# Projections moved into the waits of a long-convolution stage, and its inverse transform done in one pass: one layer of a retention, Hyena and mixture-of-experts encoder

## The chip, the cores and the metric

One NeuronCore of a Trainium2 chip runs the whole layer. The metric is device time in microseconds, the median of three runs. All five engines have their own instruction streams: TensorE (PE), VectorE (DVE), ScalarE (ACT), GpSimd (POOL) and SyncE (SP, which issues nearly all DMAs). They meet only at semaphores.

## The reference, cut to what matters

```python
h = concat(meta_tokens, x)                        # T = 528 tokens, 1024 features
proj = rms_norm(h) @ w_in                         # q, k, v, g_ret, u_hy, gate_a, gate_b
o = bidir_retention(rotary(q), rotary(k), v, ...)
y_a = (silu(g_ret) * head_rms_norm(o)) @ w_ret_out
x0, x1, vh = split(short_conv_centred(u_hy))      # 3 taps, 3 x 1024 channels
h_f, h_b = hyena_filters(T, ...)                  # sin MLP of 3 layers, 64 wide, then w4 and a window
z = x1 * vh
y_b = (x0 * (bidir_fftconv(z, h_f, h_b) + z * hy_skip)) @ w_hy_out
h = h + (sigmoid(gate_a) * y_a + sigmoid(gate_b) * y_b) @ w_o
h = h + expert_choice_moe(rms_norm(h))            # 16 experts, 66 rows each, d_ff 2048
return rms_norm(h)[16:]
```

`bidir_fftconv` transforms z and the filters, multiplies the spectra and transforms back. The kernel does all three transforms as matmuls with cosine and sine tables.

## The kernel before, in words

**Numbers.** float32 operands are split into two float16 parts, high and low, and each product is three float16 matmuls. A weight chunk (1024x256 of float32, 1 MB) comes in by DMA (`raw`). `raw_hi` on ACT casts the high part, `raw_lo` on DVE makes the low part. A PE job that uses chunk c waits for both. Three chunks are in flight.

**Jobs and PSUM.** All PE work up to the experts is a list of jobs (`job_list`). A job owns one of four PSUM slots of two banks each. `begin` makes PE wait until the slot's previous job has been read, by the semaphore and count that the list names for it, and `end` marks the job done (`tile_done`). The order of work is written out by hand in each engine's stream, and each stream is executed strictly in its order.

**The jobs around the change.** The 1024 channels of the convolution are done in two halves (`hf`), each 512 channels in four groups of 128 (`i`).
- `U(hf, part, i)` is a projection: 48 matmuls of 128x128 by 272 or 256 columns. Part 0 and part 1 are the factors of z, part 2 is x0. ACT evacuates it twice (`u_evac`), DVE applies the taps (`conv`).
- `H(l)`, l = 0 to 2, is a layer of the filter MLP: four small matmuls, then five dependent steps and an argument on DVE (`filt_arg`), then a sine on ACT (`sine`). DVE also folds the two halves of w4 (two instructions on 128x1024) and makes its low part (`w4l`), and ACT its high part (`w4h`). The low part of the last hidden layer (`hps` in DVE) is the last input of `FL`.
- `FL(hf, k)`: the filter at 128 time steps. DVE multiplies by the window, ACT and POOL split it into float16 parts; the last rows (k = 4) are split on ACT and DVE.
- `G(hf, g)` and `GM(hf)`: spectrum of the filter. ACT and DVE evacuate it (`fold`).
- `ZT(hf, k)`: z transposed; ACT and DVE split it (`z_low`).
- `Z(hf, f)`: spectrum of z at the f-th group of frequencies, five groups, the third of 16 rows. DVE multiplies it with the filter's spectrum (`spectrum`), DVE and POOL add and subtract, ACT (`spectrum_high`), POOL and, for the third, DVE split the result.
- `Y(hf, i)`: inverse transform of channel group i, 26 matmuls over the five frequency groups. DVE adds it into z (`back`) and multiplies by x0; ACT and DVE split that into the input of the later output projection.
- `QK(i)`, i = 0 to 7: query and key projections, rotated on DVE straight from PSUM. `V(c, k)` follows.

**The order on PE before.** U000, H1, U001, U002, H2, U003, then U010 FL0 FL1, U011 FL2 FL3, U012 FL4, U013, then G0 to G3, GM, ZT0 to ZT2, then U020 Z0, U021 Z1, U022 Z2, U023 Z3, Z4, then Y. The inverse is in two passes: frequency groups 0 to 3 for all four channel groups, then group 4 for all four. All four Y jobs hold their slots meanwhile, and all end together. The second half starts with U100 and is the same without H; after it come QK0 to QK7 and V.

**The other streams.** ACT and DVE follow the same order. On ACT, `sine(1)` comes after `u_evac(1)`, `sine(2)` after `u_evac(3)`. On DVE, `filt_arg(1)` and the fold of w4 come between `conv(0)` and `conv(1)`, and `filt_arg(2)` between `conv(2)` and `conv(3)`. SP issues the second window table and weight chunk 8 only when Y(0,3) is done. DVE starts QK's rotations only after the last `yb_low` of Y, a decay constant made on ACT by two functions with table loads, and `raw_lo(14)`.

**After the change's region.** V, the retention, the gated output projections and `w_o` are one nearly unbroken stretch of PE work; the router and the loop over experts follow, the latter streaming 403 MB of expert weights.

Of the kernel before, what the change touches and what calls it, by code (L numbers as in the profile page):

```python
# [92 lines left out]
def job_list():  # L93
# [10 lines left out]
    u = 0  # L104
# [9 lines left out]

    for hf in range(2):
        for part in range(3):
            for i in range(4):
                u += 1
# [6 lines left out]
                if part == 2:  # L125
                    spectrum(hf, i)
            if part == 1:
                for g in range(4):
                    add(("G", hf, g), "g_fold", hf * 4 + g + 1)
                add(("GM", hf), "g_mid", hf + 1)  # L130
                for k in range(3):
                    add(("ZT", hf, k), "zt_split", hf * 3 + k + 1)
# [79 lines left out]
def build(nc, A, out, xn2_rows, h_rows, xt_rows):  # L212
    ctx = ExitStack()
    with ctx:
# [333 lines left out]
        def _(act):  # L548
# [89 lines left out]
            for hf in range(2):  # L638
                for part in range(2):
                    for i in range(4):  # L640
                        if i % 2 == 0:
                            raw_hi(6 * hf + 2 * part + i // 2 + 2)
                        u_evac(12 * hf + 4 * part + i)
# [220 lines left out]
        def _(dve):  # L864
# [178 lines left out]
            for hf in range(2):  # L1043
                for part in range(2):
                    for i in range(4):
# [8 lines left out]
                        elif hf == 0 and i in (0, 2):  # L1054
                            filt_arg(i // 2 + 1)
                            if i == 0:
# [3 lines left out]
                        elif hf == 0 and i == 3:  # L1060
# [727 lines left out]
```

## Time and profile before

| | |
|---|---|
| median of 3 runs | 1823.16 us (1820.86 to 1824.93) |
| the profiled execution | 1827.45 us, span 1825.6 us |
| PE busy | 1496.3 us, 82% of the span |
| DVE busy | 1302.1 us, 71% |
| ACT busy | 1011.1 us, 55% |
| POOL busy | 279.4 us, 15% |
| DMA | 483.59 MB, mean 265 GB/s |

The span is what the profiler saw from the first to the last instruction, and the execution's time has 1.85 us around it. "Busy" adds up instructions. In the page's strip of 40 slices (45.6 us each) PE is at nine tenths or more in slices 4 to 16, and DMA is at nine tenths from slice 20 on, which is the experts' loop. What the change touches lies in slices 1 to 8.

### The profile page before, as it was taken

How to read it: one execution, taken by the hardware profiler on the slowest of the kernel's cores; microseconds unless marked ns; L12 is line 12 of the kernel's file. 1: busy time of each engine (PE TensorE's matmuls, PEld its weight loads, DVE VectorE, ACT ScalarE, POOL GpSimd, SP SyncE). 2: the span in 40 equal slices, each digit the busy share in tenths (PEclk: the TensorE clock that was granted, in tenths of full speed). 3: DMA queues.
4: the chain of work that ended last, by engine and by line, in shares of the span. 5: the costliest groups of instructions: out<-in, count | busy, mean ns of one | idle time of the engine just before them, and what ended most of it. 6: DMA issues, size and time to landing. Idle time of an engine off the chain costs nothing.

```text
span 1825.6 us, 42494 instructions
## 1 busy us (share of the span) xinstructions
PE 1496.3 (82%) x19312; PEld 1158.9 (63%) x19312; DVE 1302.1 (71%) x788; ACT 1011.1 (55%) x630; POOL 279.4 (15%) x133
## 2 busy tenths in 40 slices
PE   5989999999999999746887687778778866976875
PEld 4756656786788887545666565646656564665552
DVE  6856756824433334567998988998998889889984
ACT  4432533321332223357767777777777777677763
POOL 1332332200000001320451001010201110110000
PEclk9999999999999999878998999899889889998987
DMA  9301402330046431567999999999999999999993
GB/s 311 114 1 46 146 1 69 93 93 1 24 182 211 156 112 47 202 223 300 412 398 409 411 408 399 414 408 404 411 406 412 399 412 407 406 399 417 424 398 107
DMA packets 108467, 483.59 MB, mean 265 GB/s; under 512 B 6041, under 2 KB 51545, under 8 KB 91242
## 3 DMA queue, kind: packets, MB, share of 16 engines
q1 hardware_dynamic: 104030, 472.79, 66.2%
q0 software_dynamic: 3808, 9.38, 2.2%
q8 instruction: 61, 1.00, 0.2%
q10 hardware_dynamic: 556, 0.32, 0.1%
q14 instruction: 12, 0.10, 0.0%
HBM read 469.56 MB, written 12.91 MB: 264 GB/s over the span
## 4 chain that ended last, share of the span: by engine, by line
DMA 36%; PE 31%; DVE 17%; ACT 10%; issue 5%; POOL 1%; SPq 0%; ACTq 0%; DVEq 0%; POOLq 0%
PE ps_all L1302 22%; DMA slot<-in_w_exp_gate 17%; DMA slot<-in_w_exp_down 16%; DVE wl L1239 10%; ACT wh L802 6%; PE ps_all L1325 2%; PE ps_all L1431 2%; PE ps_all L1469 1%; DVE wsp L877 1%; ACT wsp L562 1%; DMA xn_rows<-xr 1%; PE ps_all L1383 1%; DMA h_rows<-ye,tok 1%; DMA xg<-xn_rows,tok 1%; DVE tmz L1018 1%
## 5 line engine op out<-in xcount | busy, mean ns | idle before, releaser
L1239 DVE SCALAR_TENSOR_TENSOR wl<-slot,wh 128x4096 f16<-128x4096 f32 x184 | 809.6, 4421 | 101.6 <-ACT wh L802 101.6
L802 ACT ACTIVATE wh<-slot 128x4096 f16<-128x4096 f32 x184 | 664.4, 3616 | 229.7 <-DMA slot<-in_w_exp_down 102.0
L1616 PE MATMUL ps_all<-xcur,wl 128*128 128x66 f16 x4096 | 425.9, 199 | 193.4 <-ACT hid L810 104.6
L1616 PEld LDWEIGHTS ps_all<-xcur,wl 128*128 128x128 f16 x4096 | 399.9, 103 | 207.8 <-ACT hid L810 105.2
L1618 PE MATMUL ps_all<-xcur,wh 128*128 128x66 f16 x4096 | 425.4, 201 | 6.1 <-issue 6.1
L1617 PE MATMUL ps_all<-xcur,wh 128*128 128x66 f16 x4096 | 425.7, 199 | 3.8 <-issue 3.7
L1618 PEld LDWEIGHTS ps_all<-xcur,wh 128*128 128x128 f16 x4096 | 400.1, 101 | 6.0 <-issue 6.0
L1617 PEld LDWEIGHTS ps_all<-xcur,wh 128*128 128x128 f16 x4096 | 400.0, 101 | 3.5 <-issue 3.4
L1302 PE MATMUL ps_all<-xnt,wsp 128*128 128x272 f16 (+1 forms) x2688 | 309.3, 277 | 0.0
L1302 PEld LDWEIGHTS ps_all<-xnt,wsp 128*128 128x128 f16 x2688 | 263.2, 98 | 45.5 <-issue 4.1
L877 DVE SCALAR_TENSOR_TENSOR wsp<-raw,wsp 128x2048 f16<-128x2048 f32 x44 | 104.4, 2373 | 142.7 <-ACT wsp L562 142.6
L1630 PE MATMUL ps_all<-wh,hidt 128*66 128x512 f16 x480 | 181.9, 379 | 18.0 <-DVE wl L1239 18.0
L1632 PE MATMUL ps_all<-wh,hidt 128*66 128x512 f16 x480 | 181.9, 379 | 0.0
L1631 PE MATMUL ps_all<-wl,hidt 128*66 128x512 f16 x480 | 181.9, 379 | 0.0
L529 POOL DMA_INDIRECT h_rows<-ye,tok x16 | 93.4, 5840 | 520.0 <-ACT ye L819 520.0
L562 ACT ACTIVATE wsp<-raw 128x2048 f16<-128x2048 f32 x44 | 83.6, 1901 | 62.0 <-PE ps_all L1302 31.1
L519 POOL DMA_INDIRECT xg<-xn_rows,tok x16 | 49.7, 3105 | 362.4 <-PE ps_all L1599 357.7
L1630 PEld LDWEIGHTS ps_all<-wh,hidt 128*66 128x66 f16 x480 | 53.3, 111 | 72.5 <-issue 25.8
L1632 PEld LDWEIGHTS ps_all<-wh,hidt 128*66 128x66 f16 x480 | 53.2, 111 | 50.4
L1631 PEld LDWEIGHTS ps_all<-wl,hidt 128*66 128x66 f16 x480 | 53.2, 111 | 46.4
L509 POOL TENSOR_TENSOR sacc<-sacc,sqr 128x528 f32<-128x528 f32 x6 | 15.2, 2539 | 366.5 <-ACT sqr L759 366.4
L1325 PE MATMUL ps_all<-wsp,xnt 128*128 128x256 f16 (+1 forms) x480 | 53.6, 273 | 4.2 <-DVE rot L1108 4.2
(253 smaller groups left out, 1557.3 us busy)
## 6 DMA issues: line engine op xcount, KB each, us to landing
slot<-in_w_exp_gate SPq DMA_DIRECT2D x64, 2048.0 KB, 24.0
slot<-in_w_exp_up SPq DMA_DIRECT2D x64, 2048.0 KB, 21.6
slot<-in_w_exp_down SPq DMA_DIRECT2D x64, 2048.0 KB, 22.6
raw<-in_w_in SPq DMA_DIRECT2D x32, 1024.0 KB, 5.9
raw<-in_w_ret_out SPq DMA_DIRECT2D x4, 1024.0 KB, 11.9
raw<-in_w_hy_out SPq DMA_DIRECT2D x4, 1024.0 KB, 9.0
raw<-in_w_o SPq DMA_DIRECT2D x4, 1024.0 KB, 5.1
win_t<-in_c_win SPq DMA_DIRECT2D x2, 1280.0 KB, 7.5
```

What stands on the lines that cost most here:

```text
L529: pool.indirect_dma_start(h_rows[:, :], bass.IndirectOffsetOnAxis(ap=tok[:, e:e + 1], axis=0), ye[:, :], None, compute_op=ALU.add).then_in ...
L562: nc.scalar.activation(wsp[n % 3][:, 0, :, :], raw[n % 3][:, :, :], ACT.Copy, scale=W_S).then_inc(S["raw_hi"], 1)
L802: nc.scalar.activation(wh[c % RING][:, :], slot[(c + 2) % SLOTS][:, :], ACT.Copy, scale=W_S).then_inc(S["w_hi"], 1)
L877: nc.vector.scalar_tensor_tensor(wsp[n % 3][:, 1, :, :], raw[n % 3][:, :, :], W_S, wsp[n % 3][:, 0, :, :], ALU.mult, ALU.subtract).then_in ...
L1239: nc.vector.scalar_tensor_tensor(wl[c % RING][:, :], slot[(c + 2) % SLOTS][:, :], W_S, wh[c % RING][:, :], ALU.mult, ALU.subtract).then_in ...
L1302: last = nc.tensor.matmul(pair(n, c, c + b - a, p), l, r[:, a:b], start=i == 0, stop=i == len(terms) - 1)
L1616: nc.tensor.matmul(dst, lo, xcur[:, k, 0, :], start=k == 0 and t % TIL == 0, stop=False, skip_group_check=True)
L1617: nc.tensor.matmul(dst, hi, xcur[:, k, 0, :], start=False, stop=False, skip_group_check=True)
L1618: last = nc.tensor.matmul(dst, hi, xcur[:, k, 1, :], start=False, stop=k == KD - 1, skip_group_check=True)
L1630: nc.tensor.matmul(dst, l[0], wh[i][:, f:f + 512], start=t == 0, stop=False)
L1631: nc.tensor.matmul(dst, l[0], wl[i][:, f:f + 512], start=False, stop=False)
L1632: last = nc.tensor.matmul(dst, l[1], wh[i][:, f:f + 512], start=False, stop=t == 15)
```

## The change

No instruction of computation is added or dropped; orders and slots change.
- H1 stands after U001, no longer before it; H2 stays after U002. On DVE the fold of w4 comes first, then `conv(1)`, then `filt_arg(1)`; `filt_arg(2)` stays after `conv(2)`. On ACT `sine(2)` with the high part of the hidden layer comes before `u_evac(3)`.
- U(hf,2,0) stands before G0, no longer between ZT2 and Z0. Its `raw_hi` and `raw_lo` (chunk 6 hf + 6) come along on ACT and DVE; its `conv` stands after the folds on DVE.
- After Z4 comes one projection that is needed anyway: U100 in half 0, QK0 in half 1. ACT evacuates U100 before the steps of Y.
- Y(hf, i) is done in one pass over five frequency groups, tile by tile, each ended by itself. The slot of the projection before it is held; the Y jobs use the three others in turn, so Y3 takes the slot of Y0, and the next projection (U101 or QK1) takes the slot of Y3.

```diff
@@ job_list
+    def channel(hf, part, i):
+        add(("U", hf, part, i), "u_evac", 2 * (12 * hf + 4 * part + i + 1))
     for hf in range(2):
-        for part in range(3):
+        for part in range(2):
             for i in range(4):
-                add(("U", hf, part, i), "u_evac", 2 * u)
-                if hf == 0 and part == 0 and i in (0, 2):
-                    add(("H", i // 2 + 1), "filt_arg", i // 2 + 2)
+                if (hf, part, i) != (1, 0, 0):
+                    channel(hf, part, i)
+                if hf == 0 and part == 0 and i in (1, 2):
+                    add(("H", i), "filt_arg", i + 1)
...
+        channel(hf, 2, 0)
+        for g in range(4):
+            add(("G", hf, g), "g_fold", hf * 4 + g + 1)
+        add(("GM", hf), "g_mid", hf + 1)
+        for k in range(3):
+            add(("ZT", hf, k), "zt_split", hf * 3 + k + 1)
+        for i in range(4):
+            spectrum(hf, i)
+            if i < 3:
+                channel(hf, 2, i + 1)
         spectrum(hf, 4)
+        if hf == 0:
+            channel(1, 0, 0)
+        else:
+            add(("QK", 0), "rot_mul", 1)
+        held = turn[0] - 1
         for i in range(4):
-            add(("Y", hf, i), "y_done", hf * 4 + i + 1)
-    for i in range(8):
+            add(("Y", hf, i), "y_done", hf * 4 + i + 1, (held + 1 + i % 3) % 4)
+    for i in range(1, 8):
         add(("QK", i), "rot_mul", i + 1)
@@ ACT
-                        elif hf == 0 and i == 3:
+                        elif hf == 0 and i == 2:
                             sine(2)
...
+                raw_hi(6 * hf + 6)
+                u_evac(12 * hf + 8)
                 for g in range(4):
...
                 for i in range(4):
-                    if i % 2 == 0:
-                        raw_hi(6 * hf + 4 + i // 2 + 2)
-                    u_evac(12 * hf + 8 + i)
                     spectrum_high(hf, i)
+                    if i == 1:
+                        raw_hi(6 * hf + 7)
+                    if i < 3:
+                        u_evac(12 * hf + 9 + i)
                 spectrum_high(hf, 4)
+                if hf == 0:
+                    u_evac(12)
@@ DVE
-                        elif hf == 0 and i in (0, 2):
-                            filt_arg(i // 2 + 1)
-                            if i == 0:
+                        elif hf == 0 and i < 3:
+                            if i:
+                                filt_arg(i)
+                            else:
                                 nc.vector.tensor_tensor(w4[:, 0:D], w4[:, 0:D], w4[:, D:2 * D], ALU.add).then_inc(S["w4_sum"], 1)
...
+                raw_lo(6 * hf + 6)
                 for g in range(4):
                     fold(hf, g)
+                conv(12 * hf + 8)
                 for k in range(3):
                     z_low(hf, k)
...
                 for i in range(4):
-                    if i % 2 == 0:
-                        raw_lo(6 * hf + 4 + i // 2 + 2)
-                    conv(12 * hf + 8 + i)
                     spectrum(hf, i)
+                    if i == 1:
+                        raw_lo(6 * hf + 7)
+                    if i < 3:
+                        conv(12 * hf + 9 + i)
                 spectrum(hf, 4)
@@ PE
+                pe.wait_ge(S["zt_split"], 3 * (hf + 1))
+                pe.wait_ge(S["zt_hi"], 3 * (hf + 1))
+                pe.wait_ge(S["zt_dup"], hf + 1)
+                for i in range(4):
+                    spectrum(hf, i)
+                    if i < 3:
+                        channel(hf, 2, i + 1)
                 spectrum(hf, 4)
+                if hf == 0:
+                    channel(1, 0, 0)
+                else:
+                    query(0)
...
                 for i in range(4):
                     n = begin(("Y", hf, i))
-                    for f in range(NT - 1):
+                    for f in range(NT):
...
-                        inverse(n, i, f)
-                pe.wait_ge(S["p_lo"], 8 * (hf + 1))
-                pe.wait_ge(S["p_hi"], 2 * NT * (hf + 1))
-                for i in range(4):
-                    end(inverse(AT[("Y", hf, i)], i, NT - 1))
-            for i in range(8):
-                chunk(C_Q + i // 2)
-                n = begin(("QK", i))
-                end(project(n, C_Q + i // 2, i % 2, xnt))
+                        last = inverse(n, i, f)
+                    end(last)
+            for i in range(1, 8):
+                query(i)
```

## Rows read from the trace of the kernel before

**Rows 1.** Windows by stage: stretch, its length, busy time (and instructions) per engine, clock, DMA.
```profile
477.00:695.00 218.00, 217.55 (x1926) 189.14 (x1927) 81.69 (x68) 64.44 (x63) 0.00 (x0) 1.00 0.42 143
...
795.00:1825.00 1030.00, 782.45 (x13950) 604.84 (x13948) 881.04 (x292) 742.87 (x314) 136.16 (x31) 0.91 0.97 388
```

**Rows 2.** The chain that ended last, in order of time: start, length, what.
```profile
477.45 218.03 PE ps_all L1302 x1928
```

**Rows 3.** Timeline of PE, first half: start, length, work, in brackets the idle time before.
```profile
40.04 2.02 PE L1302 MATMUL ps_all<-hdn,fpar 64*64 64x272 f32 x4 [5.25 <-ACT hdn L597]
...
67.28 0.38 PE L1416 MATMUL ps_all<-w4h,hps 128*128 128x512 f16 x1 [1.27 <-DVE hps L1064]
...
95.98 2.72 PE L1431 MATMUL ps_all<-filt_sum_parts,dft_g 128*128 128x512 f16 x6 [5.86 <-DVE filt_dif_rest L984]
...
118.45 5.56 PE L1302 MATMUL ps_all<-xnt,wsp 128*128 128x272 f16 x48
123.85 1.46 PE L1383 MATMUL ps_all<-zt_t,dft_z 128*128 128x512 f16 x6
...
161.37 4.12 PE L1469 MATMUL ps_all<-dft_y,psp 128*128 128x264 f16 x18 [4.23 <-POOL psp L500]
...
170.95 3.54 PE L1469 MATMUL ps_all<-dft_y,psp 128*128 128x264 f16 x30
```

**Rows 4.** Timeline of PE, second half to V, and the start of the last projection.
```profile
229.39 2.72 PE L1431 MATMUL ps_all<-filt_sum_parts,dft_g 128*128 128x512 f16 x6 [5.23 <-DVE filt_dif_rest L984]
...
358.15 2.79 PE L1325 MATMUL ps_all<-wsp,xnt 128*128 128x256 f16 x24 [1.83 <-DVE rot L1108]
363.35 45.32 PE L1325 MATMUL ps_all<-wsp,xnt 128*128 128x256 f16 x408 [2.41 <-DVE rot L1108]
...
698.43 12.64 PE L1302 MATMUL ps_all<-mixp,wsp 128*128 128x272 f16 x96 [2.96 <-DVE mixp L1169]
```

**Rows 5.** Windows of PE alone: busy (matmuls), granted clock, DMA share, GB/s.
```profile
162.00:164.00 2.00, 2.00 (x11) 0.50 0.03 8
...
360.00:362.00 2.00, 0.94 (x9) 1.00 0.41 143
```

**Rows 6.** Timeline of DVE: filter MLP, split of z, first Y, first rotation.
```profile
45.58 0.81 DVE L932 TENSOR_SCALAR farg<-ps_all,fpar 64x528 f32<-64x528 f32 x1
...
49.17 1.21 DVE L1057 TENSOR_TENSOR w<-w 128x1024 f32<-128x1024 f32 x1
...
51.56 0.76 DVE L951 SCALAR_TENSOR_TENSOR acc<-upad,par,acc 128x528 f32<-128x528 f32 x1
...
64.17 2.28 DVE L1062 SCALAR_TENSOR_TENSOR w4l<-w,w4h 64x2048 f16<-64x2048 f32 x1
66.47 0.70 DVE L1064 SCALAR_TENSOR_TENSOR hps<-hdn,hps 64x528 f16<-64x528 f32 x1
...
120.86 1.21 DVE L1005 SCALAR_TENSOR_TENSOR z_rest<-ps_all,z_rest 8x1024 f16<-8x1024 f32 x1 [0.55 <-ACT z_rest L671]
...
172.60 0.43 DVE L1033 SCALAR_TENSOR_TENSOR zt_c<-ps_all,zt_c 128x264 f32<-128x264 f32 x1 [10.82 <-PE ps_all L1469]
...
174.21 0.71 DVE L1083 SCALAR_TENSOR_TENSOR x0c<-x0c,zt_c 128x528 f32<-128x528 f32 x1
...
324.10 0.70 DVE L1106 TENSOR_TENSOR rot<-ps_all,cosT 128x528 f32<-128x528 f32 x1
```

**Rows 7.** Timeline of ACT: a raw_hi, the end of a u_evac, sine(2), the last split of Y.
```profile
53.49 1.89 ACT L562 ACTIVATE wsp<-raw 128x2048 f16<-128x2048 f32 x1
...
55.78 0.78 ACT L612 ACTIVATE acc<-ps_all,par,cw 128x528 f32<-128x528 f32 x1
...
62.80 0.64 ACT L597 ACTIVATE hdn<-farg 64x528 f32<-64x528 f32 x1 [0.87 <-DVE farg L938]
...
316.07 0.64 ACT L681 ACTIVATE ybin<-x0c 128x528 f16<-128x528 f32 x1 [2.21 <-DVE x0c L1083]
```

**Rows 8.** Timeline of POOL: the last low part of half 0's spectrum.
```profile
163.98 1.15 POOL L500 TENSOR_TENSOR psp<-tmp,psp 128x512 f16<-128x512 f32 x1
```

More of the change, by code:

```diff
@@ L102, in add @@
         jobs.append((name, sem, count, at))
-    u = 0
     for j in range(4):
@@ L124, in job_list @@
                         add(("FL", hf, k), "filt_win", 2 * (hf * NK + k) + 2)
[L125 to L132, printed above, removed]
-        spectrum(hf, 4)
+        channel(hf, 2, 0)
[8 more added lines that the diff above has]
+                channel(hf, 2, i + 1)
+        spectrum(hf, 4)
+        if hf == 0:
[3 more added lines that the diff above has]
+        held = turn[0] - 1
         for i in range(4):
-            add(("Y", hf, i), "y_done", hf * 4 + i + 1)
-    for i in range(8):
+            add(("Y", hf, i), "y_done", hf * 4 + i + 1, (held + 1 + i % 3) % 4)
+    for i in range(1, 8):
         add(("QK", i), "rot_mul", i + 1)
@@ L642, in _ @@
                             raw_hi(6 * hf + 2 * part + i // 2 + 2)
-                        u_evac(12 * hf + 4 * part + i)
+                        if (hf, part, i) != (1, 0, 0):
+                            u_evac(12 * hf + 4 * part + i)
                         if part == 1:
@@ L1384, in spectrum, with channel, query @@
                 end(last)
+            def channel(hf, part, i):
+                c = 6 * hf + 2 * part + i // 2
+                chunk(c)
+                n = begin(("U", hf, part, i))
+                if (hf, part, i) == (0, 0, 0):
+                    end(project(n, c, i % 2, xnt, xnt_there))
+                else:
+                    end(project(n, c, i % 2, xnt))
+            def query(i):
+                c = C_Q + i // 2
+                chunk(c)
+                n = begin(("QK", i))
+                end(project(n, c, i % 2, xnt))
             for hf in range(2):
-                for part in range(3):
+                for part in range(2):
                     for i in range(4):
-                        c = 6 * hf + 2 * part + i // 2
-                        chunk(c)
-                        n = begin(("U", hf, part, i))
-                        if hf == 0 and part == 0 and i == 0:
-                            end(project(n, c, i % 2, xnt, xnt_there))
-                        else:
-                            end(project(n, c, i % 2, xnt))
-                        if hf == 0 and part == 0 and i in (0, 2):
-                            filt(i // 2 + 1)
-                        if part == 2:
-                            if i == 0:
-                                pe.wait_ge(S["zt_split"], 3 * (hf + 1))
-                                pe.wait_ge(S["zt_hi"], 3 * (hf + 1))
-                                pe.wait_ge(S["zt_dup"], hf + 1)
-                            spectrum(hf, i)
-                        if part != 1:
+                        if (hf, part, i) != (1, 0, 0):
+                            channel(hf, part, i)
+                        if hf == 0 and part == 0 and i in (1, 2):
+                            filt(i)
+                        if part == 0:
                             continue
@@ L1418, in _ @@
                             end(last)
-                    if part != 1:
+                    if part == 0:
                         continue
+                    channel(hf, 2, 0)
                     def filter_sum(n, at, f0, fp, a, parities):
@@ L1456, in _ @@
                         end(last)
+                pe.wait_ge(S["zt_split"], 3 * (hf + 1))
[5 more added lines that the diff above has]
+                        channel(hf, 2, i + 1)
                 spectrum(hf, 4)
+                if hf == 0:
+                    channel(1, 0, 0)
+                else:
+                    query(0)
                 pe.wait_ge(S["dft_inv"], 32)
```

1 line of the change is left out of this document (removed).

## The prediction

> **What bounds the kernel now.** I read the windows by stage first. In the experts' stage the DMA engines are at 0.97 and PE is not the bound [rows 1], so nothing there gets shorter. That stage begins when its inputs exist, though, and they come at the end of a stretch in which PE is busy 217.55 of 218 us [rows 1] and which is the chain's own longest piece [rows 2]. So whatever time the first V tiles gain, the end gains, one for one; I take it that the experts' stage keeps its length. The question is when V begins in earnest, 363.35 us [rows 4].
>
> Then the timeline of PE ahead of it. It holds these waits: 5.25 us for the first hidden layer's sine, 1.27 for the last one's low part, 5.86 for the filter's last rows, 4.23 for the last spectrum in the middle of the inverse [rows 3]; in the second half 5.23 and again 4.23, and 1.83 and 2.41 for the rotations before V [rows 4]. Some leave the clock at half: at 162 us it is 0.50, that is 1.2 instead of 2.4 GHz; between the two waits at 360 us it stays at 1.00 [rows 5]. What half clock costs behind a wait: after 5.86 us six 512-column matmuls take 2.72 where they take 1.46 at full clock [rows 3], +1.3; after 4.23 us the 60 matmuls from 161.37 to 170.95 take 9.58 where 60 x 0.1125 is 6.75, +2.8 (0.1125 is a projection, 48 from 118.45 to 123.85) [rows 3]; after 2.96 us 96 take 12.64 instead of 10.8, +1.8 [rows 4]. Waits of 1.27 to 2.41 us left no such mark. I use 1.9 for a wait of 3 us or more (mean of the three 1.97), with ends 0 and 2.8, and 0 below 2.5.
>
> **Part 1, the filter MLP, a loss.** The reader should distrust the plainest move. PE: U000 ends at 34.8 (40.04 - 5.25), U001 at 40.2, H1 then finds its sine there. But H1's argument on DVE now stands behind the fold of w4 and conv(1). DVE before: filt_arg(1) 45.58 to 49.17 (3.59 us), fold 2.39, conv(1) from 51.56, about 1.5 (two of 0.76) [rows 6]. After: fold to 47.97, conv(1) to 49.45, filt_arg(1) to 53.05. The sine (0.64) is ready at 53.7 instead of 50.5. U002 is finished by 46.6, so PE waits 7 us for H2 and starts it at 53.8, where the old order had it at 54.0: the filled wait opens again, 13 us later. Behind it ACT casts w4 high (1.8, the shape of raw_hi), raw_hi(3) (1.89) to 57.3; raw_lo(3) 2.2 to 59.6; conv(2) to 61.05; filt_arg(2) to 64.65; sine(2) and the high part on ACT 1.2 to 65.9; only then u_evac(3), 1.27 (as the pair that ends with 55.78 + 0.78) [rows 7], to 67.2; conv(3) 1.5, w4l 2.3, hps low 0.70 [rows 6], to 71.7. FL0 starts at 71.75 instead of 67.28 [rows 3]: +4.5. The old order had conv(3) done while sine(2) was running; now it is in line behind it. PE's work up to U010 ends at 67.8 (12.0 us from H2's end, with the slow start), so it waits 4.0 us and pays +1.9. U013 ends at 96.5 instead of 90.1. Bounds for this part: +4.5 to +7.3; 0 if DVE somehow found the conv and fold free, which its unbroken instructions there exclude.
>
> **Part 2, U020 before G, half 0.** The gate of G moves with DVE to between 100.5 and 102.4 (95.98 + 4.5, + 1.9 at most). PE: 96.5 + 5.4 = 101.9. The 5.86 us wait and its +1.42 of half clock (2.94 to the next pair instead of 1.52) are gone. G0 to ZT2 at full clock: 118.45 - 95.98 - 1.42 = 21.05, ends at 122.95. The moved raw_hi, raw_lo and u_evac lie ahead of the folds: ACT reaches the first fold 0.9 us late, DVE about 2 us, and both wait 1.6 to 2.4 us between folds, so they have caught up by G2; conv(8) (1.5) fits into DVE's 6 us before z_low. But U020 was also what hid the split of z. z_low(2) ends at 122.07 [rows 6], 3.65 us after ZT2. Z0 now waits that long, to 126.6, and, a wait of this length, pays 1.9: Z0 counts as started at 128.5, against 123.85.
>
> **Part 3, a projection after Z4 and the inverse in one pass.** From Z0's start, PE has 5 x 3.02 (Z) + 4 x 5.40 = 36.7 us to Y0's start, and 20 matmuls (2.25) more until Y0 needs the last spectrum: 38.95. The DVE, ACT and POOL chain from Z0 to that spectrum has the same instructions in the same order as before; it ended at 163.98 + 1.15 = 165.13, 41.3 after Z0 [rows 3, 8]. So Y0 still waits 2.4 us in its middle, less than the 2.96 that cost clock; 0 taken, 2.8 the other end. The rest of Y0 is 0.7, then three tiles of 26 matmuls at 2.93: Y ends at Z0 + 50.9. DVE's work per tile is 2.85, so it keeps up and Y3's slot is free in time. The next projection, however, takes Y3's slot: DVE must finish four instructions of 0.43 (1.61 from 172.60 to 174.21) [rows 6]. PE waits 1.65. U101 starts at 128.5 + 50.9 + 1.65 = 181.05. Before, with U100 behind Y: 170.95 + 30 x 0.1125 + 5.4 = 179.75. Half 0 is 1.3 us behind, because it gained 5.1 and began 6.4 late.
>
> Queues: SP's window table and chunk 8 wait for Y(0,3), now 179.4, and one projection fewer lies between them and U110. Chunk 8 was split 14.7 us after Y's end; U110 starts 1.65 + 3 x 5.4 = 17.85 after it. Hidden, with 3 us to spare.
>
> **Part 4, half 1.** The DVE chain is bound by chunk 8 and follows PE by 0.2 more than before: G starts at 231.0 (229.39 + 1.4, + 0.2) [rows 4]. G to ZT2 20.96, 251.95; wait and clock 3.65 + 1.9, 257.5; Y ends at 308.4.
>
> **Part 5, QK to V, the gain.** Rotations bound this stage: DVE's 39.2 us from the first (324.10) to V's release (363.35) [rows 4, 6] hold no long wait. Before, DVE took the four tiles after all of Y. Now three are done while PE computes; after Y's end come 2.35 us (1.61 + 0.71) for the last. From the ACT split at 316.07 to the first rotation are 8.03 us [rows 6, 7] (raw_hi(14), two tables, raw_lo(14)), unchanged. So the first rotation is at 308.4 + 2.35 + 8.03 = 318.8 instead of 324.1. QK1's slot wait (1.65) is inside this; V still waits about 2 us, off no path. V is released at 358.05.
>
> **Sum.** 363.35 - 358.05 = 5.3 us. The profiled execution would take 1827.45 - 5.3 = 1822.2; taken off the median of the runs, 1823.16, it is 1817.9. A difference of 0.2% or 3.6 us is about what a measurement can tell from none, so this is little more.
>
> **Rivals.**
> A. The inverse's waits fall into half clock. Two waits, 2.4 and 1.65 us, stand within 12 us of each other in both halves. For it: 2.96 us did it. Against: 1.83 and 2.41, 5.2 us apart, did not [rows 4, 5]. Price 2.8 (60 matmuls' worth) x 2 = +5.6: total +0.3, no change. The Trainium skill, "TensorE: Matmul & The Clock Gate", section "A second HAM failure mode: psum-queue depth-cycling", says that PE which idles briefly but often between groups, cycling through PSUM, swings between the clocks. By that rule this rival would be the outcome. In this trace no pair of short waits shows it.
> B. Slower: half clock behind every reopened wait, at the dearest price. The waits are at FL0, both first Z, both Y0 and U101 (QK1's is in DVE's shadow). Six at 2.8 are 16.8 where the forecast has 5.7: 11.1 more, total +5.8, 1829.0. The change breaks even where the six cost 11.0 together, 1.8 each, and is 0.2% slower from 2.45 each. For it: 2.8 was measured in this very inverse [rows 3]; against: the price was 1.3 to 1.4 before the G matmuls, and nothing behind waits under 2.5 us.
> C. Full clock is kept after 3.65 and 4.0 us: -5.7, total -11, 1812. For it: nothing between 2.41 and 2.96 is known; against: 2.96 lost it.
> D. The change does all it says, the waits at H, G, and Y vanish and none opens: 5.25 + 1.3 + two halves of 14 less, about -24, 1799 (V's wait for DVE aside). Against: the order of instructions on DVE in part 1 and z_low's position.
> E. That the change does nothing on the path: part 1's loss as large as both halves' gain. It would need 5 us more in part 1; it is within A.
>
> **Chances.** Forecast 0.55 (own range -2.5 to -8.5, 1814.5 to 1820.5), A with E 0.20, B 0.08, C 0.13, D 0.04. The range 1810 to 1825 holds the forecast's own, A, most of C and leaves out B and D. Faster: four fifths of the forecast, C and D, 0.61; same: a fifth of the forecast and most of A, 0.28; slower 0.11.
>
> **What would show it.** In the trace after: H2's matmuls at about 53.8 behind a wait of 7 us; FL0 near 71.7 behind 4 us; no wait before G; 3.65 us before each first Z, clock 0.50 behind it; 2.4 us inside Y0; 1.65 us before U101 and QK1; the last ybin split 2.4 us behind Y instead of 8.5; V's big block at 358. It is wrong if FL0 starts before 69 or after 74, if the first Z does not wait, if half clock follows the short waits, or if the end does not follow V's start.

## The result, and the profile after

Twenty runs of each kernel, taken in turn on one chip, gave these times:

| | before | after |
|---|---|---|
| median | 1825.43 us (1820.86 to 1828.02) | 1822.2 us (1812.49 to 1825.5) |
| the profiled execution | 1827.45 us, span 1825.6 | 1825.5 us, span 1823.7 |
| start of V's long block | 363.35 us | 361.60 us |

The ratio is 0.9981, with a 95% interval of 0.9972 to 0.9990: 3.4 us faster, 1.8 to 5.1. Forecast were 5.3 us and 1817.9. Of the 4.3 us between 1817.9 and 1822.2, 2.3 lie in the starting point: the three runs from which the forecast subtracted had their median at 1823.16, and twenty have it at 1825.43. The other 2 are the gain itself, 3.4 or less instead of 5.3.

The first lines of the page of the kernel after, span and busy time per engine, in us and as a share of the span:

```profile
span 1823.7 us, 42494 instructions
PE 1498.1 (82%) x19312; PEld 1158.3 (64%) x19312; DVE 1300.6 (71%) x788; ACT 1010.6 (55%) x630; POOL 284.8 (16%) x133
```

PE has 1.8 us more busy time than before, with the same work. That alone proves little: a second execution of the same kernel, below, has 1493.6 us, and more than half of that difference lies in the experts' stage (779.9 against 782.6 us from 790 to 1820 us). The two stages that the prediction took as fixed stand as they stood in [rows 1, 2]. Here are the windows by stage of the kernel after (stretch, length, busy time and instructions of PE, PEld, DVE, ACT, POOL and SP, granted clock, DMA share, GB/s):

```profile
471.00:690.00 219.00, 217.75 (x1913) 188.93 (x1912) 80.98 (x67) 64.73 (x64) 0.00 (x0) 1.00 0.42 143
...
790.00:1823.00 1033.00, 782.61 (x13952) 604.49 (x13952) 881.06 (x292) 742.96 (x314) 137.79 (x33) 0.91 0.97 388
```

The timeline of PE, kernel after: start, length, work, in brackets the idle time ahead and who ended it. It answers to [rows 3, 4].

```profile
53.65 2.02 PE L1321 MATMUL ps_all<-hdn,fpar 64*64 64x272 f32 x4 [6.48 <-ACT hdn L606]
71.75 0.38 PE L1439 MATMUL ps_all<-w4h,hps 128*128 128x512 f16 x1 [3.50 <-DVE hps L1080]
...
75.39 7.58 PE L1321 MATMUL ps_all<-xnt,wsp 128*128 128x272 f16 x48
...
102.93 1.46 PE L1455 MATMUL ps_all<-filt_sum_parts,dft_g 128*128 128x512 f16 x6
...
127.65 2.74 PE L1402 MATMUL ps_all<-zt_t,dft_z 128*128 128x512 f16 x6 [3.52 <-DVE z_rest L1020]
...
170.59 3.10 PE L1504 MATMUL ps_all<-dft_y,psp 128*128 128x264 f16 x18 [2.06 <-POOL psp L509]
...
183.64 21.76 PE L1321 MATMUL ps_all<-xnt,wsp 128*128 128x272 f16 x192 [1.76 <-DVE zt_c L1051]
...
258.04 2.74 PE L1402 MATMUL ps_all<-zt_t,dft_z 128*128 128x512 f16 x6 [3.52 <-DVE z_rest L1020]
...
302.32 2.19 PE L1504 MATMUL ps_all<-dft_y,psp 128*128 128x264 f16 x18 [2.06 <-POOL psp L509]
...
313.70 37.96 PE L1321 MATMUL ps_all<-xnt,wsp 128*128 128x272 f16 x336 [1.76 <-DVE zt_c L1051]
...
361.60 45.33 PE L1344 MATMUL ps_all<-wsp,xnt 128*128 128x256 f16 x408 [1.87 <-DVE rot L1127]
```

Read the brackets first. G, at 102.93, has none any more, where it had 5.86 [rows 3]. The first Z of each half, which had none, has 3.52. The wait inside the inverse went from 4.23 to 2.06. Then read the lengths: 48 matmuls behind FL0 take 7.58 where 5.56 is full clock [rows 3]; six 512-column matmuls at full clock take 1.46, and behind 3.52 us they take 2.74. The same 18 matmuls of the inverse take 3.10 at 170.59 and 2.19 at 302.32, behind the same 2.06 us.

### The profile page after: what moved, and what is told of

It reads as the page before. It is cut to its first block, busy times and chain, and to the rows that moved or that the text cites. A ratio compares the mean times of both kernels' runs of the same rounds, so it can differ in the third digit from the quotient of the medians.

```text
span 1823.7 us, 42494 instructions
## 1 busy us (share of the span) xinstructions
PE 1498.1 (82%) x19312; PEld 1158.3 (64%) x19312; DVE 1300.6 (71%) x788; ACT 1010.6 (55%) x630; POOL 284.8 (16%) x133
## 4 chain that ended last, share of the span: by engine, by line
DMA 36%; PE 32%; DVE 16%; ACT 9%; issue 5%; POOL 2%; SPq 0%; ACTq 0%; DVEq 0%; POOLq 0%
PE ps_all L1321 22%; DMA slot<-in_w_exp_down 16%; DMA slot<-in_w_exp_gate 16%; DVE wl L1258 10%; ACT wh L817 6%; PE ps_all L1344 2%; PE ps_all L1455 2%; DMA slot<-in_w_exp_up 1%; ACT wsp L571 1%; PE ps_all L1402 1%; DVE wsp L892 1%; DMA h_rows<-ye,tok 1%; DMA xn_rows<-xr 1%; DMA xg<-xn_rows,tok 1%; PE ps_all L1648 1%
## 5 line engine op out<-in xcount | busy, mean ns | idle before, releaser
L538 POOL DMA_INDIRECT h_rows<-ye,tok x16 | 97.8, 6111 | 520.7 <-ACT ye L834 520.7
## 6 DMA issues: line engine op xcount, KB each, us to landing
raw<-in_w_ret_out SPq DMA_DIRECT2D x4, 1024.0 KB, 11.8
```

Of the source, the lines that this page charges most:

```text
L538: pool.indirect_dma_start(h_rows[:, :], bass.IndirectOffsetOnAxis(ap=tok[:, e:e + 1], axis=0), ye[:, :], None, compute_op=ALU.add).then_in ...
```

## The experiments

In every run I compare the start of V's long block, because the rest of the program has nearly the same length in all of them:

| kernel | V starts | span | span after V's start | median of its runs | ratio to before (95%) |
|---|---|---|---|---|---|
| before | 363.35 | 1825.6 | 1462.2 | 1825.43 | 1 |
| after | 361.60 | 1823.7 | 1462.1 | 1822.2 | 0.9981 (0.9972 to 0.9990) |
| after, again | 360.53 | 1821.7 | 1461.2 | 1823.04 | 0.9990 (0.9976 to 1.0005) |
| old MLP order, rest new | 354.23 | 1816.6 | 1462.4 | 1815.6 | 0.9952 (0.9934 to 0.9969) |
| only projection after Z4 and inverse | 356.95 | 1818.2 | 1461.2 | 1817.79 | 0.9966 (0.9950 to 0.9981) |
| new MLP order alone | 369.33 | 1830.7 | 1461.4 | 1830.14 | 1.0022 (1.0012 to 1.0032) |
| after, waits filled | 354.19 | 1813.3 | 1459.1 | 1813.87 | 0.9944 (0.9924 to 0.9964) |
| old MLP order, waits filled | 348.32 | 1806.7 | 1458.4 | 1806.85 | 0.9895 (0.9876 to 0.9913) |
| old MLP order, slots turned | 351.73 | 1811.6 | 1459.9 | 1814.19 | 0.9936 (0.9919 to 0.9953) |
| arguments early, filled, turned | 343.92 | 1800.9 | 1457.0 | 1803.64 | 0.9882 (0.9862 to 0.9902) |

A profile is one execution, a median is of several. The ratios were taken in three batches, each against its own runs of the kernel before: the first two rows in one; the kernel again, the old MLP order, the inverse and the first filling in the second (before 1824.94); the new MLP order alone and the last three rows in the third, on another chip (before 1826.2). Across batches only the ratios can be compared.

### The same program once more

No edit: the kernel after, to see which of its times belong to the program and which to one execution.

> The changed kernel once more, unaltered. Theory: the places and lengths of PE's waits are fixed by the program (7 us at H2, 3.5 at FL0, 3.5 at both first Z, 2.1 in both Y0, 1.7 at U101 and QK1), and only what the clock does behind them differs from one execution to the next. Then the waits come out within 0.2 us of these, while V starts anywhere from 352 us (no half clock) to 364 (2.8 behind each). Rival: the waits themselves vary, by a us or more, because of DMA or of the engines beside PE; then the half clock is a fixed price and the waits differ.

PE of this second execution of the kernel after:

```profile
71.50 0.59 PE L1439 MATMUL ps_all<-w4h,hps 128*128 128x512 f16 x1 [4.05 <-DVE hps L1080]
...
127.18 2.74 PE L1402 MATMUL ps_all<-zt_t,dft_z 128*128 128x512 f16 x6 [3.52 <-DVE z_rest L1020]
...
171.38 2.19 PE L1504 MATMUL ps_all<-dft_y,psp 128*128 128x264 f16 x18 [2.08 <-POOL psp L509]
...
257.17 2.74 PE L1402 MATMUL ps_all<-zt_t,dft_z 128*128 128x512 f16 x6 [3.52 <-DVE z_rest L1020]
...
360.53 45.33 PE L1344 MATMUL ps_all<-wsp,xnt 128*128 128x256 f16 x408 [1.90 <-DVE rot L1127]
```

The waits are the program's: at the two first Z and inside both inverses they are the same to 0.02 us. Two are not within the 0.2 us expected: FL0's is 4.05 instead of 3.50, H2's 7.21 instead of 6.48. Their ends moved by only 0.25 us; what differs is how fast PE did the matmuls ahead of them (the 96 between H2 and FL0 took 12.09 us here and 12.64 in the first execution, where 10.97 is full clock). What half clock costs behind the waits is not the program's. I read it from stretches that hold the same work in every kernel: at full clock 41.45 us lie between the start of the first Z and the last spectrum's matmuls in Y0 (124.61 to 166.07 in the kernel with its waits filled, below, whose clock is 1.00 throughout), 11.38 between those and the next projection, and 28.24 between FL0 and U020 done (67.19 to 95.43 with the old MLP order). What a stretch takes over that is its half clock:

| stretch, behind its wait | after | after, again | old MLP order |
|---|---|---|---|
| FL0 (3.50, 4.05, 0.88 us) | +2.9 | +2.7 | 0 |
| first Z, half 0 (3.52) | +1.5 | +2.7 | +1.4 |
| Y0, half 0 (2.06) | +1.7 | 0 | +1.7 |
| first Z, half 1 (3.52) | +2.8 | +2.6 | +2.8 |
| Y0, half 1 (2.06) | 0 | 0 | 0 |
| sum | 8.9 | 8.0 | 5.9 |

So the forecast's 5.7 us for these five were too few, and the price differs between executions and between the two halves of one. The prices are not independent of each other: with the fourth kernel of this kind, below (slots turned: Z +1.7 and 0, Y0 0 and +1.7), Y0 paid 1.7 in the three halves in which Z had paid 1.5 or less, and nothing in the five in which Z had paid 1.7 or more. No run here shows why. In this batch the kernel's ratio is 0.9990 with an interval that includes one: a gain of 3 us is at the edge of what a handful of runs can tell.

### The old order of the filter MLP, everything else new

H1 goes back ahead of U001, `filt_arg(1)` back ahead of the fold of w4 and of `conv(1)`, `sine(2)` back behind `u_evac(3)`.

```diff
-                if hf == 0 and part == 0 and i in (1, 2):
-                    add(("H", i), "filt_arg", i + 1)
+                if hf == 0 and part == 0 and i in (0, 2):
+                    add(("H", i // 2 + 1), "filt_arg", i // 2 + 2)
...
-                        elif hf == 0 and i == 2:
+                        elif hf == 0 and i == 3:
                             sine(2)
...
-                        elif hf == 0 and i < 3:
-                            if i:
-                                filt_arg(i)
-                            else:
+                        elif hf == 0 and i in (0, 2):
+                            filt_arg(i // 2 + 1)
+                            if i == 0:
```

> Only the filter MLP's order is as before (H1 behind U000, filt_arg(1) ahead of the fold of w4, sine(2) behind u_evac(3)); the rest is the changed kernel. Theory: part 1 is a loss of 4.5 us of order plus 3.3 of half clock behind the wait that it opens at FL0. FL0 starts at 67.1 instead of 71.75, G at 96.0 instead of 103.1, V near 354.5 instead of 361.6; the time is 6 to 8 us below the changed kernel, ratio to before near 0.9945. Rival: part 1 was in the shadow of DVE's chain or a gain (H1's 5.25 us wait is back); then V starts at 361 or later and the ratio stays at 0.998.

PE of this kernel:

```profile
67.19 0.38 PE L1438 MATMUL ps_all<-w4h,hps 128*128 128x512 f16 x1 [0.88 <-DVE hps L1079]
...
95.89 1.45 PE L1454 MATMUL ps_all<-filt_sum_parts,dft_g 128*128 128x512 f16 x6 [0.46 <-DVE filt_dif_rest L999]
...
163.46 3.19 PE L1503 MATMUL ps_all<-dft_y,psp 128*128 128x264 f16 x18 [2.06 <-POOL psp L509]
...
354.23 45.32 PE L1343 MATMUL ps_all<-wsp,xnt 128*128 128x256 f16 x408 [1.67 <-DVE rot L1126]
```

FL0 starts 4.56 us earlier than in the kernel after and its half clock is gone, so G starts 7.04 earlier (95.89 against 102.93), and V 7.37. The medians say 1815.6 against 1823.04: 7.4. The other parts of the change bring 9.1 us at V (363.35 - 354.23), and the new order of the MLP takes four fifths of that away. The line at 163.46 is half 0's Y0 of the table's third column: 18 matmuls in 3.19 us where 2.19 is full clock.

### The new order of the filter MLP alone

The kernel before with nothing but the same places turned the other way.

```diff
-                if hf == 0 and part == 0 and i in (0, 2):
-                    add(("H", i // 2 + 1), "filt_arg", i // 2 + 2)
+                if hf == 0 and part == 0 and i in (1, 2):
+                    add(("H", i), "filt_arg", i + 1)
...
-                        elif hf == 0 and i == 3:
+                        elif hf == 0 and i == 2:
                             sine(2)
...
-                        elif hf == 0 and i in (0, 2):
-                            filt_arg(i // 2 + 1)
-                            if i == 0:
+                        elif hf == 0 and i < 3:
+                            if i:
+                                filt_arg(i)
+                            else:
```

> The kernel before with only the new order of the filter MLP. Theory: a loss by itself, 4.5 us of order at FL0 (71.7 instead of 67.3) and about 3 us of half clock behind the wait that it opens. But before G the old kernel has a wait of 5.86 us on DVE's chain, so the half clock on PE is hidden there and only the 4.5 us reach G (100.5 instead of 96.0); V starts near 368, time 4 to 5 us above the kernel before, ratio 1.0025. Rival: the order is a gain by itself, which the rest of the change spoils; V at 360 or less, ratio below 1. Second rival: all 7.5 us arrive, ratio 1.004.

PE of this kernel:

```profile
71.73 0.38 PE L1417 MATMUL ps_all<-w4h,hps 128*128 128x512 f16 x1 [3.35 <-DVE hps L1065]
...
101.82 2.72 PE L1432 MATMUL ps_all<-filt_sum_parts,dft_g 128*128 128x512 f16 x6 [4.10 <-DVE filt_dif_rest L984]
...
168.40 3.85 PE L1470 MATMUL ps_all<-dft_y,psp 128*128 128x264 f16 x18 [4.24 <-POOL psp L500]
...
369.33 46.99 PE L1326 MATMUL ps_all<-wsp,xnt 128*128 128x256 f16 x408 [2.18 <-DVE rot L1109]
```

FL0 is 4.45 us later than in [rows 3], G 5.84 and V 5.98, and the kernel is 0.22% slower than before, with an interval that leaves out one. The loss by itself is thus shown from both sides. Its size at G lies between the theory's 4.5 and the second rival's 7.5; the 1.3 us over 4.5 would be a part of FL0's half clock that passes through DVE's chain, which no run shows by itself. The old inverse is priced differently here, too. Behind the same 4.2 us of wait its half clock costs 1.7 us in each half (from 168.40 the next projection follows after 11.81 us), where the kernel before paid 2.8 (12.96), and behind the wait at G 2.6 where that paid 1.4.

### Only the projection after Z4 and the inverse in one pass

The old MLP order, and U(hf,2,0) back between ZT2 and Z0 on PE, ACT and DVE.

```diff
-        channel(hf, 2, 0)
         for g in range(4):
             add(("G", hf, g), "g_fold", hf * 4 + g + 1)
...
             add(("ZT", hf, k), "zt_split", hf * 3 + k + 1)
+        channel(hf, 2, 0)
```

> The filter MLP as before and U(hf,2,0) back between ZT2 and the first Z; only the projection after Z4 and the inverse in one pass remain of the change. Theory: U020's move is worth its wait before G (5.86 and 5.23, plus 1.4 of half clock each) minus the wait and half clock before the first Z (3.5 plus 1.7 to 3.0 each), 1.4 to 2.2 a half; so without it V starts 2 to 4 us later than with it (356.5 to 358.5 against 354.5), time 3 us above the kernel with only the MLP's order undone. Rival: the move is worth the whole wait before G, 7 a half, as no wait opened elsewhere; then V at 368. Second rival: the move is a loss, as the wait at Z sits on the chain and the one at G did not; then V at 354 or earlier.

PE of this kernel:

```profile
96.54 2.72 PE L1453 MATMUL ps_all<-filt_sum_parts,dft_g 128*128 128x512 f16 x6 [5.91 <-DVE filt_dif_rest L999]
...
227.95 2.72 PE L1453 MATMUL ps_all<-filt_sum_parts,dft_g 128*128 128x512 f16 x6 [5.25 <-DVE filt_dif_rest L999]
...
356.95 46.99 PE L1343 MATMUL ps_all<-wsp,xnt 128*128 128x256 f16 x408 [2.10 <-DVE rot L1126]
```

The waits before G are back, those before Z gone. V starts at 356.95, and its block takes 46.99 instead of 45.32 because it fell to half clock behind 2.10 us. Against the kernel with U(hf,2,0) moved this is 2.7 us at V and 2.2 in the medians, while the intervals of the two ratios overlap, so the size rests on one execution of each. The move exchanges a wait of 5.3 to 5.9 us for one of 3.5, twice, and keeps half clock behind each. From FL0 to QK1 it saves 1.7 us here (241.0 without it, 239.3 with it), and would save 3.3 had the other kernel's Y0 not happened to pay 1.7 where this one's paid nothing: some 2 to 3 us for both halves, where 5.4 us of work were moved into each wait. Against before, the inverse and the projection after Z4 bring 6.4 us at V and 7.2 in the medians: they are the change's gain.

### The waits filled with matmuls that nobody needs

The kernel after, with 28 matmuls of 264 columns ahead of the waits of FL0 and of the first Z, and 14 inside Y0, into a PSUM slot that the next job overwrites. They leave the result as it is; they only keep PE working.

```diff
+            def keep_warm(n, count):
+                for _ in range(count):
+                    nc.tensor.matmul(pair(n, 0, HT), xnt[:, 0, 0, 0:128], xnt[:, 0, 0, 0:HT], start=True, stop=True)
...
                         if hf == 0 and i == 0:
+                            keep_warm(begin(("FL", 0, 0)), 28)
                             pe.wait_ge(S["hps_hi"], 1)
...
+                keep_warm(begin(("Z", hf, 0)), 28)
                 pe.wait_ge(S["zt_split"], 3 * (hf + 1))
...
                         if i == 0:
+                            if f == NT - 1:
+                                keep_warm(begin(("Y", hf, 1)), 14)
                             pe.wait_ge(S["p_hi"], 2 * (NT * hf + f + 1))
```

> The changed kernel with matmuls that compute nothing needed, written to PSUM slots that are free and overwritten afterwards: 28 of 264 columns ahead of FL0's wait, 28 ahead of each first Z's, 14 ahead of the last spectrum's in each Y0. They fill 3.15, 3.15 and 1.6 us of waits of 3.5, 3.5 and 2.1, so they delay nothing. Theory: what the forecast got wrong is the price of half clock (9.8 us in the profiled execution, 5.7 forecast); with PE busy in the waits the clock stays full behind them and V starts at 352, 10 us before the profiled execution and 8 before the median one; ratio to before near 0.994. Rival: the clock falls for another reason (its phase or the load), and V starts at 356 to 362 with half clock in the same places; ratio 0.998.

The windows of PE in this kernel (stretch, length, busy, granted clock, DMA share, GB/s):

```profile
90.00:200.00 110.00, 106.98 (x796) 1.00 0.18 55
200.00:360.00 160.00, 154.06 (x1187) 1.00 0.21 65
```

And its timeline of PE, at two of the filled waits and before G in half 1:

```profile
124.61 1.47 PE L1402 MATMUL ps_all<-zt_t,dft_z 128*128 128x512 f16 x6 [0.37 <-DVE z_rest L1020]
...
166.07 2.19 PE L1510 MATMUL ps_all<-dft_y,psp 128*128 128x264 f16 x18 [0.50 <-POOL psp L509]
...
228.49 1.45 PE L1460 MATMUL ps_all<-filt_sum_parts,dft_g 128*128 128x512 f16 x6 [1.20 <-DVE filt_dif_rest L999]
```

The inputs still come when they come, so the waits themselves are not shorter (3.5 us of useless work and rest where 3.5 us of idleness were). Yet the clock is 1.00 from 90 to 360 us, and V starts at 354.19: 7.4 us before the kernel after, 6.3 before its second execution. The table's 8.9 and 8.0 us of half clock would give more. Half 1 pays 1.20 back before G, for a chain on ACT and DVE that is bound by the DMA of weight chunk 8. Less that, 7.7 and 6.8 are left, within half a microsecond of what was gained, and the 1.20 are about half of what is missing to the expected 352. On ACT:

```profile
187.45 1.91 ACT L571 ACTIVATE wsp<-raw 128x2048 f16<-128x2048 f32 x1 [8.73 <-DMA raw<-in_w_in]
```

From this cast to G are 41.0 us, here and in the kernel with its slots turned. The chunk came late here: the cast starts 11.8 us after the end of Y, against 9.9 in the kernel after (191.75 behind 181.87), where the same 41.0 us left G 0.5 us to spare. That PE was earlier is not the cause, since SP issues the chunk when Y ends, and Y is earlier too.

### The same filling with the old order of the MLP

The kernel with the old MLP order, 28 such matmuls before each first Z and 14 in each Y0; none at FL0.

> The kernel with the MLP's order undone, with 28 matmuls of no use in each first Z's wait and 14 in each Y0's (none at FL0, where the wait is 0.9 us). Theory: the half clock behind these waits cost 1.4 + 1.7 + 2.8 us in that kernel's profiled execution. They go; up to 1.2 us come back at the second G, because weight chunk 8 is then late. V starts at 348.4 to 349.6 instead of 354.2; ratio to before 0.992. Rival: the clock at these waits is random and costs little on average; ratio 0.9952 as without the filling matmuls.

PE of this kernel:

```profile
120.58 1.47 PE L1401 MATMUL ps_all<-zt_t,dft_z 128*128 128x512 f16 x6 [0.37 <-DVE z_rest L1020]
...
162.02 2.19 PE L1508 MATMUL ps_all<-dft_y,psp 128*128 128x264 f16 x18 [0.49 <-POOL psp L509]
...
348.32 45.32 PE L1343 MATMUL ps_all<-wsp,xnt 128*128 128x256 f16 x408 [1.67 <-DVE rot L1126]
```

354.23 - 348.32 = 5.9 us at V, which is what the table's third column adds up to. Nothing else differs between these two kernels, so this shows that what stood in the stretches was half clock behind the waits. The 1.2 us feared at the second G did not come back: chunk 8's cast starts 10.0 us behind Y here, and G does not wait. By the ratios, 0.9952 and 0.9895, the time fell by some 10 us, 4 more than V's start explains; see the last section.

### The slots of the inverse turned

The old MLP order, and Y0 to Y3 on other slots, so that U101 and QK1 take the slot of Y1, which has been read by then, instead of that of Y3.

```diff
-            add(("Y", hf, i), "y_done", hf * 4 + i + 1, (held + 1 + i % 3) % 4)
+            add(("Y", hf, i), "y_done", hf * 4 + i + 1, (held + 1 + (i + 2) % 3) % 4)
```

> The kernel with the MLP's order undone, with Y's slots turned by two: Y0 and Y3 take the slot that comes last in turn, so U101 and QK1 find the slot of Y1. Theory: the waits of 1.76 us before U101 and QK1 go. The first is worth 1.7 us at most, less what the second G then waits for DVE (chunk 8 late); the second is worth nothing, as DVE's chain from the last Y to V is 49.7 us with or without it. V starts 49.7 us behind the end of the second Y, and 0.5 to 1.7 us earlier than 354.2 if half clock falls as there; ratio 0.9945 to 0.995. Rival: PE bounds QK as well; then V starts 48 us behind Y's end and the gain is 3.4 us.

PE of this kernel:

```profile
224.83 1.46 PE L1454 MATMUL ps_all<-filt_sum_parts,dft_g 128*128 128x512 f16 x6 [1.51 <-DVE filt_dif_rest L999]
...
249.56 1.47 PE L1401 MATMUL ps_all<-zt_t,dft_z 128*128 128x512 f16 x6 [3.52 <-DVE z_rest L1020]
...
291.01 3.15 PE L1503 MATMUL ps_all<-dft_y,psp 128*128 128x264 f16 x18 [2.08 <-POOL psp L509]
...
302.14 4.10 PE L1320 MATMUL ps_all<-xnt,wsp 128*128 128x272 f16 x35
...
351.73 45.32 PE L1343 MATMUL ps_all<-wsp,xnt 128*128 128x256 f16 x408 [2.18 <-DVE rot L1126]
```

The waits before U101 and QK1 are gone, and bring little. In half 0 the 1.76 us come back as 1.51 before G, from the same chain of chunk 8 (cast at 183.80, 41.0 us ahead of G). In half 1 V still starts 49.6 us behind Y's end (302.14), as with the wait: it was in DVE's shadow. V is 2.5 us earlier, and almost all of that is the draw of half clock, 3.4 us here against 5.9. The lines at 249.56 and 291.01 show it: behind 3.52 us of wait the six matmuls of the first Z take 1.47, full speed, and behind 2.08 us the 18 of Y0 take 3.15 instead of 2.19.

### Everything together, and the arguments first

The filter's arguments go ahead of all other work on DVE: `filt_arg(1)` before the fold of w4, `filt_arg(2)`, `w4l` and the low part of `hps` before `raw_lo(3)`, `conv(2)` and `conv(3)`; H1 stands behind U001, H2 behind U003. The filling at Z and Y and the turned slots are in, and SP issues chunks 8 and 9 without waiting for Y(0,3).

```diff
-                if hf == 0 and part == 0 and i in (1, 2):
-                    add(("H", i), "filt_arg", i + 1)
+                if hf == 0 and part == 0 and i in (1, 3):
+                    add(("H", i // 2 + 1), "filt_arg", i // 2 + 2)
...
-                if n == 7:
+                if n == 9:
                     sp.wait_ge(S["tile_done"], AT[("Y", 0, 3)] + 1)
...
+                        elif hf == 0 and i == 0:
+                            filt_arg(1)
...
+                        elif hf == 0 and i == 1:
+                            filt_arg(2)
...
+                            raw_lo(3)
+                            conv(2)
+                            conv(3)
```

> The changed kernel put right: H1 behind U001 and H2 behind U003, on DVE filt_arg(1) ahead of the fold of w4 and filt_arg(2), w4l and the low part of the hidden layer ahead of raw_lo(3), conv(2) and conv(3); useless matmuls in the waits of first Z and Y0; Y's slots turned by two; chunks 8 and 9 issued before the wait for Y(0,3). Theory: FL0 at about 60 instead of 67.3, but DVE's queue takes most of it back; G at 90 to 92 instead of 96; with clock (5.9), slot (1.7) and chunk 8, V starts at 340 to 344, time 19 to 23 us below before, ratio 0.989. Rival: DVE bounds the filter stage so that FL0's lead is worth nothing at G (96); then V at 346, ratio 0.9905.

PE of this kernel:

```profile
59.29 0.38 PE L1446 MATMUL ps_all<-w4h,hps 128*128 128x512 f16 x1 [1.24 <-DVE hps L1080]
...
71.07 0.61 PE L1446 MATMUL ps_all<-w4h,hps 128*128 128x512 f16 x1 [2.48 <-DVE tmp L993]
...
93.15 1.46 PE L1462 MATMUL ps_all<-filt_sum_parts,dft_g 128*128 128x512 f16 x6
...
343.92 46.99 PE L1347 MATMUL ps_all<-wsp,xnt 128*128 128x256 f16 x408 [2.41 <-DVE rot L1130]
```

1803.64 us, 0.9882 of the kernel before (0.9862 to 0.9902): by the ratios, 22 us less than before and 18 less than after. FL0 starts at 59.29 instead of 71.75, G at 93.15 instead of 102.93, a little later than the 90 to 92 expected, since FL3, which takes FL0's slot, now waits 2.48 us for FL0's window product on DVE, and half clock behind it costs 3.1 us more (9.86 us from there to FL4, where it is 6.79 in the kernel before). The four edits were run together, so this run divides nothing between them.

## Why the prediction was right or wrong, by its own steps

**What bounds the kernel: right.** The end follows V's start, from 343.92 to 369.33 us, while what comes behind it keeps its length within 5.4 us. It is not exact: 1462.4 to 1457.0, shortest where the kernel is fastest. Between before and after it differs by 0.1 us, so the miss lies ahead of V.

**Part 1, a loss: right, and too small.** FL0 was forecast at 71.75 behind 4.0 us; it starts at 71.75 behind 3.50. The chain on DVE is the forecast's within 0.2 us, as the kernel after shows it:

```profile
52.50 0.43 DVE L953 TENSOR_SCALAR farg<-farg 64x528 f32<-64x528 f32 x1
...
67.15 0.77 DVE L966 SCALAR_TENSOR_TENSOR acc<-upad,par,acc 128x528 f32<-128x528 f32 x1 [2.56 <-ACT acc L621]
...
70.94 0.70 DVE L1080 SCALAR_TENSOR_TENSOR hps<-hdn,hps 64x528 f16<-64x528 f32 x1
```

`conv(3)` starts at 67.15 where 67.2 was worked out, and DVE stood idle 2.56 us ahead of it, waiting for the `u_evac(3)` that is in line behind `sine(2)`. The half clock behind FL0 is the first mis-sized term: 1.9 forecast, 2.9 and 2.7 measured.

**Part 2: right in its mechanism.** No wait before G, and a new one of 3.52 (3.65) before the first Z. Z starts at 127.65 instead of 126.6, later by FL0's 1.0. Its price, 1.9 forecast, was 1.5 and 2.8.

**Part 3: the waits right, one price wrong.** Y0 waits 2.06 us (2.4), U101 1.76 (1.65). But the step that priced waits below 2.5 us at nothing fell: behind 2.06 us half 0 lost 1.67. Windows of PE in the kernel after (busy, clock, DMA share, GB/s):

```profile
128.00:130.00 2.00, 2.00 (x6) 0.50 0.00 0
170.00:172.00 2.00, 1.41 (x12) 0.92 0.00 0
172.00:174.00 2.00, 2.00 (x11) 0.50 0.00 0
302.00:304.00 2.00, 1.68 (x15) 1.00 0.94 317
```

The second and third lines are half 0's Y0, the fourth half 1's: the same instructions behind the same wait, at 0.50 in one and at 1.00 in the other.

The 3 us that chunk 8 was given to spare at U110 were the wrong margin. The chain behind the chunk goes on to G, and there it had 0.5 us to spare. It cost nothing in the kernel after, but 1.20 and 1.51 in two of the others.

**Parts 4 and 5: right.** G in half 1 starts at 233.32 instead of 231.0, which is what half clock had added by then. From there on the stages keep their forecast lengths (24.7 from G to Z, 24.6 forecast). What follows the inverse is exact, as ACT and DVE of the kernel after show:

```profile
314.33 0.64 ACT L696 ACTIVATE ybin<-x0c 128x528 f16<-128x528 f32 x1 [2.28 <-DVE x0c L1102]
```

```profile
322.35 0.70 DVE L1125 TENSOR_TENSOR rot<-ps_all,cosT 128x528 f32<-128x528 f32 x1
```

Y ends at 311.94 (313.70 less the 1.76 us of wait), the last split of Y comes 2.4 us behind it instead of 8.5, the first rotation 10.4 behind it (10.4 forecast), and V 49.66 (49.65 forecast).

**The sum.** V was forecast at 358.05 and starts at 361.60, 3.55 us late. Of these, 3.2 are half clock, 8.9 instead of 5.7: FL0 +1.0, Z -0.4, Y0 +1.7, Z in half 1 +0.9. The other 0.35 are roundings of stretches between. So the step that failed is one term of the sum, the price of half clock behind a wait: 5.7 us forecast, 8.9 and 8.0 measured, and the filling of the waits shows that it is half clock. It was made from one mean of three places, each seen in one execution, and a threshold from three waits that had happened to cost nothing. Both hid how widely the price varies: 0 to 2.8 us behind 3.52 us of wait, 0 or 1.67 behind some 2.1. The starting point has its own draw: two of the three places behind the mean, the G and the inverse of the kernel before, cost 2.6 and 1.7 in the new MLP order alone instead of 1.4 and 2.8. The profiled executions lie 2.0 us (before) and 3.3 us (after) above the medians, so the 3.55 us at V are not the miss of the median, which is 2.

**The rivals.** A came about once in the four Y0 of the two executions of the kernel after, at 1.67 us instead of 2.8; the 1.76 us before U101 cost nothing in either. The Trainium skill, "TensorE: Matmul & The Clock Gate", section "A second HAM failure mode: psum-queue depth-cycling", says that a PE idling briefly but often between groups falls back and forth between its two clocks; this trace agrees in part only. The clock fell to 0.50 at 172 us, but behind a single wait of 2.06 us for a spectrum, and behind the same wait at 302 it stayed at 1.00. B was the right mechanism at half its strength: the six waits cost 8.9, it needed 11.0 to break even. C needs 3.5 us to cost nothing, which happened once in eight such places (slots turned, half 1). D's waits did open where the prediction said, at FL0 and Z. Its terms add up to 34.6 us as they stand, and the prediction doesn't say how they become its 24. The last experiment came within 5 us of its 1799, but needed another order on DVE, filled waits, other slots and an earlier chunk 8 for it. E is excluded by the two runs of the MLP order, which cost 6.0 to 7.4 us where E needed over 11; against the 9.1 us that the other parts brought, though, it was nearer than it looks.

## What to carry to other kernels

When a wait is filled by moving work, look up what that work was hiding at its old place, and at what now stands ahead of each argument on the engine that makes it: here the matmuls moved well and the small DVE steps were moved behind bulk work, which cost four fifths of the gain. Where a wait on TensorE is of 2 us or more, the runs here price it as itself plus 0 to 3 us of half clock, a range and not a mean; and where a wait can't be removed, try matmuls of no use in it, which brought 0.4 to 0.6% here.

## What the runs showed of the hardware that had not been expected

- The price of half clock differs from one execution to the next, and between like places of one. Behind waits of 3.52 us at the first Z: +1.4, +1.5, +1.7, +2.6, +2.7, +2.8, +2.8, and 0. Behind 2.1 to 2.5 us it was +1.67 in six places (three Y0, three starts of V), +3.1 in one (FL3, everything together), and more often nothing.
- It does not always begin at the wait. In the kernel after, FL0's first matmul at 71.75 takes 0.38 us, full speed, and the same shape at 73.23 takes 0.61 (its clock falls without any new wait); in the second execution the first already takes 0.59.
- The first gather of the experts' stage, POOL's indirect DMA, took 2.08 us on POOL in the two fastest kernels and 6.95 to 7.96 in the others, with the same instructions. POOL in the kernel before, then in the last one:

```profile
784.21 6.95 POOL L519 DMA_INDIRECT xg<-xn_rows,tok  x1 [4.35 <-DMA xn_rows<-xr]
```

```profile
767.15 2.08 POOL L528 DMA_INDIRECT xg<-xn_rows,tok  x1 [4.50 <-DMA xn_rows<-xr]
```

PE then waits 9.3 us for its rows in the last kernel, 9.7 in the other fast one, and 13.5 in the kernel after. Beyond V's start the two gained 3.7 and 5.1 us (1462.1 to 1458.4 and 1457.0 in the table). Of these, 3.4 and 2.5 are there by the matmul behind this gather, which starts 431.2 us after V in the kernel after and 427.9 and 428.7 in the two; the rest comes later. Why the gather was short in these two was not found: no run changed this step by itself.
